# Roots of the group norm and of batch 0's row norms as a power on GpSimd

## What was changed

The square root on ScalarE and the reciprocal on VectorE are replaced by a power of -0.5 on GpSimd, for the eight group norms (four heads, two batches) and for the ten pairs of row norms of batch 0. For the row norms, GpSimd adds the epsilon in an instruction of its own ahead of the power. The exponent comes from a small tile of constants. GpSimd's queue gets these parts in the common order, so the requests for the weights of head 1, the gate weights and those of head 2 move behind the row norms that they now stand among. In the group norm, the halving of the mean moves ahead of the variance instruction. Square roots of the output stage and of batch 1's row norms stay as they were.

```diff
--- before.py
+++ after.py
@@ -212,6 +212,8 @@
         o_shT = take(96)
         o_S0 = take(2 * 4096)
         self.eps = v32(take(4), 1)
+        self.mhalf = v32(take(64), 16)
+        self.ve = [v32(take(8), 2) for _ in range(2)]
         self.ssq, self.sd, self.rs, self.oss, self.osd, self.ors = [[v32(take(8), 2) for _ in range(2)]
                                                                     for _ in range(6)]
         P0 = self.P0 = self.off
@@ -438,11 +440,8 @@
         dma(out=out, in_=in_).then_inc(s.up("const", s.total.get("const", 0), by=16), 16)
 
 
-    q.wait_ge(("xn0", 11))
-    load_head(0, 1)
-    q.wait_ge(("xn0", 19))
-    dma(out=M.WADG, in_=wada_v[:, :, 2048:3072]).then_inc(s.up("wadg", by=16), 16)
-    load_head(0, 2)
+    e.memset(M.mhalf, -0.5).then_inc(s.up("mhalf"), 1)
+    q.wait_ge(("mhalf",))
 
     def loads(b, h, sd, p):
 
@@ -467,6 +466,31 @@
             e.tensor_copy(out=M.S[:, 0, 0, :], in_=M.S0[:, b, h, 0, :])
             e.tensor_copy(out=M.S[:, 1, 15, :], in_=M.S0[:, b, h, 1, :]).then_inc(s.up("S0c", b, h), 1)
 
+        def RS(k):
+
+            q.wait_ge(("ssq0", 2 * k + 1))
+            if k >= 2:
+                q.wait_ge(("rs0", k - 2))
+            e.tensor_scalar(out=M.ve[k % 2], in0=M.ssq[k % 2], scalar1=EPS, scalar2=None, op0=ALU.add).then_inc(
+                s.up("ve0", k), 1)
+            q.wait_ge(("ve0", k))
+            if k >= 2:
+                q.wait_ge(("xn0", 2 * k - 3))
+            e.tensor_tensor(out=M.rs[k % 2], in0=M.ve[k % 2], in1=M.mhalf[:, 0:2], op=ALU.pow).then_inc(
+                s.up("rs0", k), 1)
+            if k == 7:
+                load_head(0, 1)
+
+        def CP(h):
+            if h == 0:
+                q.wait_ge(("xn0", 19))
+                dma(out=M.WADG, in_=wada_v[:, :, 2048:3072]).then_inc(s.up("wadg", by=16), 16)
+                load_head(0, 2)
+
+        def T(h):
+            q.wait_ge(("var", b, h))
+            e.tensor_tensor(out=M.rrs[0], in0=M.rvar[0], in1=M.mhalf, op=ALU.pow).then_inc(s.up("grs", b, h), 1)
+
         def ST(h, sd, p):
             if sd == 0 and p == 0:
                 start(h)
@@ -475,7 +499,7 @@
                 e.tensor_copy(out=M.S[:, sd, to, :], in_=M.st[sd][c % 2]).then_inc(s.up("cast%d" % sd, b, h, to), 1)
             loads(b, h, sd, p)
 
-        retention_order(b, ST=ST)
+        retention_order(b, RS=RS, ST=ST, T=T, S0=CP)
         if b == 0:
             q.wait_ge(("xcopy",))
             for t in range(NT):
@@ -910,13 +934,9 @@
             if u:
                 q.wait_ge(("ssq0", u - 1))
             if u >= 4:
-                q.wait_ge(("sd0", u // 2 - 2))
+                q.wait_ge(("ve0", u // 2 - 2))
             act(M.junk0, M.xa[u % 12], ACTF.Square, scale=1.0 / 32,
                 accum_out=M.ssq[u // 2 % 2][:, u % 2:u % 2 + 1]).then_inc(s.up("ssq0", u), 1)
-
-        def RS(k):
-            q.wait_ge(("ssq0", 2 * k + 1), ("eps",), ("rs0", k - 2) if k >= 2 else None)
-            act(M.sd[k % 2], M.ssq[k % 2], ACTF.Sqrt, bias=M.eps).then_inc(s.up("sd0", k), 1)
 
         def EV(g):
             q.wait_ge(("xT0", 4 * g + 3), ("aff",))
@@ -985,10 +1005,6 @@
             act(piece[:, :, 128:256], piece[:, :, 128:256], ACTF.Copy, scale=M.kq[:, 4 + h:5 + h]).then_inc(
                 s.up("KFB", b, h, p), 1)
 
-        def T(h):
-            q.wait_ge(("var", b, h))
-            act(M.rtA[0], M.rvar[0], ACTF.Sqrt).then_inc(s.up("gsd", b, h), 1)
-
         def N(h, p):
             q.wait_ge(("nb", b, h))
             for c in range(4 * p, 4 * p + 4):
@@ -999,7 +1015,7 @@
         def used(*_):
             ring.next()
 
-        retention_order(b, TAB=TAB, SQ=SQ, RS=RS, EV=EV, CV=CV, S0=S0, AB=AB, F=F, P=P, RG=RG, X=X, T=T, N=N, KV=used, SC=used, OTp=used)
+        retention_order(b, TAB=TAB, SQ=SQ, EV=EV, CV=CV, S0=S0, AB=AB, F=F, P=P, RG=RG, X=X, N=N, KV=used, SC=used, OTp=used)
 
     def out(b):
         def OUT(t):
@@ -1100,10 +1116,6 @@
                 q.wait_ge(("expD", h))
                 ts(M.DT[:, h, :], M.tmpD[h], QK_SCALE, None, ALU.mult).then_inc(s.up("DT", h), 1)
 
-        def RS(k):
-            q.wait_ge(("sd0", k))
-            e.reciprocal(out=M.rs[k % 2], in_=M.sd[k % 2]).then_inc(s.up("rs0", k), 1)
-
         def SCL(u):
             q.wait_ge(("rs0", u // 2))
             if u >= 4:
@@ -1228,10 +1240,9 @@
             tt(tA, tA, tA, ALU.mult)
             chain(tt(tB, bn[:, :, 2], bn[:, :, 5], ALU.add))
             chain(ts(tB, tB, 1.0 / 128, EPS, ALU.mult, ALU.add))
+            ts(m, m, 0.5, None, ALU.mult)
             stt(var, tA, 0.25, tB, ALU.mult, ALU.add).then_inc(s.up("var", b, h), 1)
-            ts(m, m, 0.5, None, ALU.mult)
-            q.wait_ge(("var", b, h), ("gsd", b, h))
-            chain(e.reciprocal(out=rs, in_=M.rtA[0]))
+            q.wait_ge(("grs", b, h))
             stt(nb, m, -1.0, rs, ALU.mult, ALU.mult).then_inc(s.up("nb", b, h), 1)
 
         def OT(h, p):
@@ -1247,7 +1258,7 @@
                 banks[(name, *key)] = ring.next()
             return note
 
-        retention_order(b, RS=RS, SCL=SCL, ADA=ADA, EV=EV, CK=CK, S0=S0, GT=GT, TAB=TAB, F=F, R=R, X=bank_of("X"), QD=QD, KV=bank_of("KV"), ST=ST, SC=bank_of("SC"), PT=PT, BN=BN, T=T,
+        retention_order(b, SCL=SCL, ADA=ADA, EV=EV, CK=CK, S0=S0, GT=GT, TAB=TAB, F=F, R=R, X=bank_of("X"), QD=QD, KV=bank_of("KV"), ST=ST, SC=bank_of("SC"), PT=PT, BN=BN, T=T,
                         OTp=bank_of("OTp"), OT=OT)
 
     def out(b):
```

## What the kernel has to compute

```python
def rms_norm(x, gain):
    y = xf * lax.rsqrt(jnp.mean(xf * xf, axis=-1, keepdims=True) + EPS)
    return y * gain

def gated_retention(o, r_gate, gn_gain):
    mu = jnp.mean(o, axis=-1, keepdims=True)
    var = jnp.mean(jnp.square(o - mu), axis=-1, keepdims=True)
    o = ((o - mu) * lax.rsqrt(var + EPS)).reshape(...)
    return o * gn_gain * jax.nn.silu(r_gate)
...
h_c = modulate(rms_norm(ctx, g_pre), shift_c, scale_c)
h = modulate(rms_norm(x, g_pre), shift, scale)
f_in, f_gate, q, k, v, r_gate = jnp.split(h @ w_in, IN_SPLITS, axis=-1)
q = axial_rotary(q) * QK_SCALE; k = axial_rotary(k)
ret = bidirectional_retention(q, k, v, decay_logit, st_fwd, st_bwd)
y = concat(fourier_branch(f_in, f_gate, w_fourier), gated_retention(ret, r_gate, gn_gain)) @ w_out
x_next = x + gate * rms_norm(y, g_post)
```

## The kernel as it stood

| what | value |
|---|---|
| time, median of 3 runs | 757.28 us (756.56 to 759.56) |
| span of the profiled execution, slowest core | 756.6 us (the cores: 745.9 to 756.6) |
| TensorE matmul busy | 615.8 us, 81% |
| VectorE busy | 406.4 us, 54% |
| ScalarE busy | 407.8 us, 54% |
| GpSimd busy | 107.9 us, 14% |
| mean granted TensorE clock, slowest core | 0.966 |

### One profiled run, no edit

The page is one execution under the profiler, slowest core; times in us unless marked ns, Lnnn a source line. Parts: engine busy times, 40 slices in busy tenths (PEclk is TensorE's granted clock), DMA queues, the critical chain, the costliest instruction groups (busy, mean ns, idle before and its releaser), DMA issues.

```text
span 756.6 us, 13631 instructions; the slowest of 8 cores (745.9 to 756.6 us)
## 1 busy us (share of the span) xinstructions
PE 615.8 (81%) x4272; PEld 358.9 (47%) x4272; DVE 406.4 (54%) x929; ACT 407.8 (54%) x779; POOL 107.9 (14%) x301
## 2 busy tenths in 40 slices
PE   0327667879979897799888899989898888799994
PEld 0214345645656555445444455646455555354441
DVE  2033655775766662412366666776767633122776
ACT  6036944383473762654677657482847636542332
POOL 4000011322113121000011132212131210000000
PEclk9999978999999999999999999999999999999998
DMA  8999538059986028440199987003000086400784
GB/s 184 180 205 307 88 42 127 1 61 190 168 130 96 2 32 127 125 80 1 57 206 215 187 129 101 2 1 113 1 2 1 1 144 104 88 1 1 226 302 167
DMA packets 30305, 79.35 MB, mean 105 GB/s; under 512 B 2966, under 2 KB 13462, under 8 KB 30108
## 3 DMA queue, kind: packets, MB, share of 16 engines
q1 hardware_dynamic: 14988, 49.62, 26.4%
q0 software_dynamic: 15248, 28.88, 25.7%
HBM read 77.99 MB, written 25.17 MB: 136 GB/s over the span
## 4 chain that ended last, share of the span: by engine, by line
PE 58%; DVE 12%; DMA 11%; issue 9%; ACT 8%; POOL 1%; DVEq 1%; SPq 0%; ACTq 0%; POOLq 0%
PE ps L627 14%; PE ps L697 11%; PE ps L511 7%; PE ps L634 6%; ACT R L865 6%; DMA R<-w_in 6%; DVE R L1065 4%; PE ps L611 4%; DMA R<-R 4%; DVE R L1057 3%; DVE R L1062 2%; PE ps L566 2%; PE ps L654 2%; DMA R<-x 1%; PE ps L644 1%
## 5 line engine op out<-in xcount | busy, mean ns | idle before, releaser
L865 ACT ACTIVATE R<-ps 128x512 bf16<-128x512 f32 (+6 forms) x366 | 217.3, 626 | 289.0 <-PE ps L627 106.0
L627 PE MATMUL ps<-R 128*128 128x384 bf16 x1024 | 194.1, 340 | 18.9 <-DMA R<-w_in 9.8
L627 PEld LDWEIGHTS ps<-R 128*128 128x128 bf16 x1024 | 99.1, 101 | 82.5 <-issue 30.8
L1065 DVE SCALAR_TENSOR_TENSOR R<-R,ps 128x128 f32<-128x128 f32 x240 | 83.2, 347 | 72.5 <-PE ps L654 40.5
L1057 DVE TENSOR_TENSOR R<-R 128x1024 bf16<-128x1024 bf16 (+4 forms) x212 | 111.9, 567 | 17.0 <-ACT R L865 6.3
L697 PE MATMUL ps<-R 128*128 128x512 bf16 x512 | 113.3, 379 | 0.0
L475 POOL CAST R<-R 128x128 bf16<-128x128 f32 x240 | 72.6, 303 | 240.3 <-DVE R L1065 240.2
L865 ACT ACTIVATE R<-R 128x512 bf16<-128x512 bf16 (+7 forms) x164 | 96.1, 624 | 8.6 <-DMA R<-x 4.4
L1057 DVE TENSOR_TENSOR R<-ps,R 128x512 bf16<-128x512 f32 (+2 forms) x82 | 50.6, 634 | 75.6 <-PE ps L540 66.0
L697 PEld LDWEIGHTS ps<-R 128*128 128x128 bf16 x512 | 49.3, 98 | 57.4 <-issue 0.9
L865 ACT ACTIVATE R<-ps,R 128x128 bf16<-128x128 f32 (+1 forms) x138 | 56.4, 516 | 26.1 <-DVE R L1065 24.8
(11 more groups left out here) (70 smaller groups left out, 512.2 us busy)
## 6 DMA issues: line engine op xcount, KB each, us to landing
R<-x SPq DMA_DIRECT2D x48, 512.0 KB, 7.0
out<-R POOLq DMA_DIRECT2D x16, 512.0 KB, 9.0
out<-R SPq DMA_DIRECT2D x16, 512.0 KB, 4.4
R<-w_in POOLq DMA_DIRECT2D x6, 1024.0 KB, 18.7
R<-w_ada POOLq DMA_DIRECT2D x8, 512.0 KB, 24.3
R<-w_out POOLq DMA_DIRECT2D x2, 2048.0 KB, 18.5
R<-R SPq DMA_DIRECT2D x64, 64.0 KB
R<-ctx SPq DMA_DIRECT2D x4, 512.0 KB, 13.7
```

What stands on the lines that cost most here:

```text
L627: ins = e.matmul(ps[t % 2][:, 0:384], M.hT[:, ic, t * 128:(t + 1) * 128], W(ic, 1024 + h * 512, 1408 + h * 512), start=ic == 0, stop=ic == 7)
L865: return e.activation(out=out, in_=in_, func=func, **kw)
L1065: return e.scalar_tensor_tensor(out=out, in0=in0, scalar=sc, in1=in1, op0=op0, op1=op1)
```

## On the chip

The edit cost 1.4% of the run time.

| | before | after |
|---|---|---|
| time, median | 757.92 us | 769.49 us (768.61 to 769.90) |
| ratio to before, 95% interval | | 1.0138 (1.0118 to 1.0158) |
| span, mean of the 8 profiled cores | 752.1 us | 763.5 us |
| TensorE busy, mean of the 8 cores | 610.9 us | 618.2 us |
| table loads of ScalarE | 27 | 6 |

The kernel became slower by 1.4%, although ScalarE lost 30 us of busy time.

A forecast was written before the change was run, and what follows sets the result against it. The prediction took TensorE (81% busy) to bound the kernel. Its sum was 757.3 - 8 (group norms) - 1 (loads back to SiLU) - 3 (row norms) = 745 us, put at 746 us for other waits taking over, range 738 to 755.

The forecast's parts named there:

- The table loads: On ScalarE: about 19 of 27 loads at 1.28 us go, about 24 us less ScalarE work, not all on the path.
- The price of the power: At each group norm: GpSimd's power on 128x16 estimated at 0.5 to 1 us with hops, beside a 0.30 us cast.
- about 1 us gained a head, 8 us in all: At the eight group norms: power on GpSimd replaces load, root and reciprocal, gaining about 1 us a head, 8 us.
- the two smaller terms: Gains outside the group norm's chain: 1 us from loads back to SiLU, 3 us from batch 0's row norms.
- The way to the other side: Rival: GpSimd's power takes 4 us a call, delaying eight group norms and ten row-norm pairs, 775 us; slower given 0.07.
- The loads back to SiLU: After each group norm, where ScalarE has slack: removing these loads gives perhaps 0 to 2 us in all.
- The row norms: Batch 0's norm stretch: five loads on the chain at 0.8 us each, 4 us less about 1 us for GpSimd.
- The weights of head 1: In batch 0's norm stretch: requested some microseconds later, expected to stay hidden.

## Afterwards

### Why the prediction was wrong

The main cause of the measured outcome is the length of one instruction. The group norm waits for the power of 16 columns on GpSimd, and that takes 2.92 us, eight times in a core's run. It replaced a table load, a square root and a reciprocal that took 2.06 us together with their hops (from the variance's end to the bias's start; it is 3.19 us after). From variance to bias the group norm grew from 2.40 us to 3.52 us, and the kernel from 757.9 us to 769.5 us. With a multiplication in the power's place as the only difference, at 0.22 us, the same kernel took 745.3 us.

The wait reaches TensorE through the engines that take their work in order. ScalarE waits for the bias with a copy out of PSUM behind it. VectorE waits for the power with the updates of the scan state behind it, and the last of these ended TensorE's stop ahead of its transposes: 2.70 us at head 2 of batch 0, and 0.74 us before. Over all cores and group norms the transposes begin 6.85 us after the variance's start, 5.14 us before, and 4.04 us with the multiplication.

**The table loads.** The prediction counted about 19 of 27 loads gone. 21 are gone, and ScalarE's busy time fell from 407.8 us to 378.2 us. The count was right in the main, and outside the waited-for path no gain of it can be seen. The Trainium skill, "ScalarE activation tables: per-element evaluation and per-set limits", section "What a function is on this engine", puts two functions of different sets one table load of 1283 ns apart; the trace agrees, with 1283 ns a load and a square root that starts within 0.01 us of its load's end.

**The price of the power (the step that failed).** No row of the kernel before held a power, and the prediction priced 16 columns with both hops at 0.5 to 1 us, from a cast of 128 columns that takes 0.30 us. The instruction alone takes 2.92 us, and the hops some 0.15 us and 0.1 us. A cast or a multiplication doesn't stand in for it: 16 columns multiplied take 0.22 us, and the power takes 0.74 us for 2 columns, 1.66 us for 8 and 2.92 us for 16, about 0.155 us for each column. So the term of the sum "about 1 us gained a head, 8 us in all" was in truth 1.12 us lost a head, 9 us in all. With a multiplication in the power's place, 0.48 us with its hops, the kernel took 745.3 us, beside the forecast of 746 us. That nearness is in part luck: there the path shortened by 1.58 us a head, 12.6 us in all, where 8 us were counted, and the two smaller terms gave less than was counted, as told below.

The Trainium skill, "GPSIMD Engine Reference", section "4.1 Engine selection", names VectorE for an elementwise add, multiplication or maximum and calls GpSimd about twice as slow with two inputs. On 16 columns the traces show less of a difference: 0.18 us for a two-input instruction on VectorE and 0.22 us for the multiplication on GpSimd. The choice of operation weighs far more here: 0.22 us or 2.92 us on the same tile and the same engine.

**The way to the other side.** The prediction named a slow power as its strongest rival, at 4 us a call and 775 us. At the eight group norms that is the mechanism that was measured, at 2.92 us and 769.5 us, but slower was given a chance of only 0.07. At the ten pairs of row norms, where the rival expected the same loss, it didn't happen: there the power takes 0.74 us, and head 0's group norm begins earlier than before, at 150.4 us against 152.9 us.

**What a microsecond of this path costs.** The prediction counted each microsecond in a group norm as one microsecond of the kernel. Three kernels that differ in the instructions on GpSimd alone give the ratios 0.9829, 0.9993 and 1.0138 at 0.82, 2.42 and 3.52 us from variance to bias. That is 0.0164 x 757.9 = 12.4 us for 8 x 1.60 = 12.8 us more, and then 0.0145 x 757.9 = 11.0 us for 8 x 1.10 = 8.8 us more. So the price is about one to one at first and perhaps 1.25 later. The intervals don't separate the two. The traces put both above one to one: from head 0's variance to head 3's in batch 1, a stretch with three group norms, it takes 133.5 us with the multiplication, 139.4 us before and 144.0 us after. That is 5.9 us for 3 x 1.58 = 4.7 us of path and 4.6 us for 3 x 1.12 = 3.4 us, so about 1.25 and 1.4.

Part of the added time is spent at a lower clock. Over the eight cores the mean span grew by 11.4 us with the change, and 7.3 us of that is TensorE's busy time, for the same 4272 matmuls. After the longer stops more of the time runs at the lower of the clock's two levels (1.2 in place of 2.4 GHz). In the 20 us around a group norm the mean granted clock was below full in 27 of 64 cases before, in 52 after, and in none with the multiplication. That the stop at a group norm lets the clock fall is argued and not shown: the clock wasn't changed by itself, and a stop alone doesn't settle it. In the kernel with the multiplication TensorE stopped in the middle of a projection for 2.83 us until 202.0 us on one core and for 3.38 us until 201.2 us on another, and in the 15 us behind either the granted clock stayed full.

**The loads back to SiLU.** The prediction gave them 0 to 2 us. A kernel with the power over 8 of the 16 columns and a multiplication over the others has the old length from variance to bias and 6 loads in all, and it took 758.5 us, ratio 0.9993 (0.9954 to 1.0031). No gain is visible outside the path, though the interval leaves room for up to about 3.5 us.

**The row norms.** The prediction gave them 3 us: 0.8 us for each of five loads on the chain of waits, less 1 us for GpSimd. The chain of before holds only three pieces of loads there, 1.28, 0.55 and 0.08 us, 1.9 us in all, so the 4 us were too much by this reading as well. Head 0's group norm indeed begins 3.3 us earlier with the row norms' power alone, but by head 3's group norm 0.5 us is left, and the kernel took 755.5 us beside 758.1 us, ratio 0.9980 (0.9957 to 1.0004). Half of what is lost on the way, 1.4 us, is longer stops of TensorE between 190 and 226 us for which the trace names no releaser; the rest stays open. With the group norm's power alone, the kernel took 774.7 us, ratio 1.0212, and with both 1.0138: there the row norms gave 0.7%. What makes that part worth more in the slower kernel stays open. The weights of head 1, asked for 6 us later in the changed kernel and 4 us later in the one with the row norms' power alone, show up in no wait of TensorE on the core whose rows are read.

**Rivals.** That GpSimd, held for 2.92 us, delays its copies and casts of the scan states was tested by giving it the same power at the same moment with nobody waiting for the result: 758.0 us, ratio 0.9985 (0.9967 to 1.0004), as with the row norms' power alone within the intervals. The intervals leave up to about 3 us for it. That the hop or the place in the queue costs the time was tested by the multiplication, which keeps both.

### What to carry to other kernels

An instruction whose operation no row shows has no price: a cast or a multiplication on the same engine doesn't bound a power, so give its length a wide range, and ask at which length the sum changes sign (here near 1.8 us for 16 columns, by 2.92 us less the 1.12 us that were lost; with 1.66 us and a multiplication of 0.20 us ahead of it the kernel took as long as before). Removed work counts only where somebody waits for its end: 27 us of table loads left ScalarE, and with the path from variance to bias at its old length no gain could be measured. Where an engine works in order, what it waits for holds up everything behind it, so the length of a small side chain can set the pace of TensorE. Here two engines passed the wait on, ScalarE and VectorE, and the row that ended TensorE's stop named VectorE: look which of them came last before shortening one.

### What the hardware showed unexpectedly

GpSimd's power costs by the column, on 128 partitions in float32: 0.74 us for 2 columns, 1.66 us for 8, 2.92 us for 16, and a multiplication of 16 takes 0.22 us. No other arithmetic of GpSimd in this kernel, not even 128 columns of cast at 0.30 us, comes near it. With GpSimd held for 23.4 us more in all and nobody waiting for the result, the kernel's time didn't change beyond its interval, though VectorE waited 4.9 us instead of 3.2 us for GpSimd's casts.

TensorE's stops of 1 to 6 us between 190 and 226 us, with no releaser in the trace, differ from core to core. On average over the cores they add up to 0.8 us in the trace of before and to 1.4 to 4.0 us in the six others. They are as large as the smaller effects looked for here, and nothing here shows where they come from.
